# Projection, recurrence and attention moved into one block, with later stages' first loads placed over arrays that are free

### What does this kernel compute?

```python
hn = rms_norm(h, mix_norm[i])
z = hn @ w_in[i]                                  # 2048 x 1024 times 1024 x 3584
zq, zf, zi, zg, dq, dk, dv = jnp.split(z, SPLITS, axis=-1)
o_hgrn = hgrn2_mixer(zq, zf, zi, zg, ...)         # 4 heads, key and value 128 wide
o_diff = diff_attention(dq, dk, dv, ...)          # 4 heads, two causal softmaxes each
mix = jnp.concatenate([o_hgrn, o_diff], axis=-1)
h = h + mix @ w_out[i]
h = h + grouped_moe(rms_norm(h, ffn_norm[i]), ...)
h = h + rms_norm(p[i] @ ple_proj[i], ple_norm[i]) * jax.nn.sigmoid(h @ ple_gate[i])

# recurrence, in chunks:
o = o_inter + jnp.einsum("bhts,bhsv->bhtv", scores, vc)
state = jnp.exp(last)[..., None] * state + jnp.einsum("bhsd,bhsv->bhdv", kc * jnp.exp(last - cum), vc)
# attention, per block of 128 queries:
probs = jax.nn.softmax(jnp.where(mask, scores, MASK_VALUE), axis=-1)
weights = probs[:, :, 0] - lam * probs[:, :, 1]
o = jnp.einsum("bhqk,bhkv->bqhv", weights, v)
```

### What does the change do?

The three stages become one block, so each engine runs on from one stage's instructions to the next one's. The closing waits for stores and the two barriers are gone. In their place stand waits at the head of each engine's next stage: `products_done` (the projection's last results are out of PSUM), `units_done`, and for attention `banks_done` and `arrays_done`. The SBUF arrays are put in another order and are partly shared, so the first loads of the recurrence need only that x, the weights, or the products are done with, beside their own source in HBM. Attention's constants are loaded at tile 9 of the recurrence, its first values at tile 12 and the first head's queries and keys at tiles 12 to 14, into space beyond the recurrence's arrays. The arithmetic stays the same. The diff, cut, without the lines whose indentation alone changes (whole bodies move out by one level; context lines stand as in the new kernel):

```diff
-def project_in(nc, x, mix_norm, w_in, hgrn_lb, q_norm, k_norm, ident_in, resets_in, hgrn_q, hgrn_f, hgrn_k, tok, parts, qkT):
+def place_attention(nc, front, tok, qkT, lam_q1, lam_k1, lam_q2, lam_k2, subln, ident_in, causal_in):
+    at = Place(nc, front.stack, "att", front)
+    with ExitStack() as over:
+        at.stack = over
...
+        front.rec_small = [at.sb("rec_eps", [P, 1]), at.sb("rec_eL", [P, 2, NH])] + [at.sb(n, [P, NH]) for n in ("rec_oss", "rec_oln", "rec_ors")]
+        first_v = at.sb("v0", [P, NT, P])
+        early = [at.sb(n, [P, 2, S], F32R) for n in ("qs0", "khi0", "klo0")]
+        front.pr1 = at.sb("pr1", [P, 3, S])
+        front.o = at.sb("o", [P, NT, P])
+        front.v = [first_v] + [at.sb(f"v{h}", [P, NT, P]) for h in range(1, NH)]
+    with ExitStack() as over:
+        at.stack = over
+        late = [at.sb(n, [P, 2, S], F32R) for n in ("qs1", "khi1", "klo1")]
+        front.pr0 = at.sb("pr0", [P, 4, S])
+        front.wT = at.sb("wT", [P, 2, 4, P])
+        front.osq = at.sb("osq", [P, 4, P])
+    front.qs, front.khi, front.klo = ([early[i], late[i]] for i in range(3))
...
+    def load_constants(sp):
...
+    def load_v(sp, h):
+        sp.dma_start(front.v[h][:], tok[:, 4 * HW + h * P:4 * HW + (h + 1) * P].rearrange("(t p) c -> p t c", p=P)).then_inc(front.v_in[h], 16)
...
+    def load_qk(pool, h, k, cut, sem):
+        dst, r, which, part = ((front.qs, 0, 0, 0), (front.khi, 0, 1, 0), (front.khi, 1, 1, 0), (front.klo, 0, 1, 1),
+                               (front.klo, 1, 1, 1), (front.qs, 1, 0, 1))[k]
+        pool.dma_start(dst[h % 2][r * HD:(r + 1) * HD, :, cut],
+                       qkT[which, part].rearrange("(c d) h s -> d c h s", d=HD)[:, :, h, cut]).then_inc(sem, 16)
...
+    def prepare_constants(dve):
+        dve.memset(front.eps[:], EPS).then_inc(front.eps_set, 1)
+        dve.wait_ge(consts_in, 16 * 7)
...
+def project_in(nc, block, front, x, mix_norm, w_in, hgrn_lb, q_norm, k_norm, ident_in, resets_in, hgrn_q, hgrn_f, hgrn_k, tok, parts, qkT):
 
@@ -159,5 +228,13 @@
 
     with ExitStack() as stack:
-        at = Place(nc, stack, "in")
+        at = Place(nc, stack, "in", front)
+        xs = at.sb("xs", [P, 2, D])
+        xn = at.sb("xn", [P, D])
+        xT = at.sb("xT", [P, KD, GW])
+        wraw = at.sb("wraw", [P, RAW, KD // 2, HW])
+        hhi = at.sb("hhi", [P, KD, GW], F32R)
+        hlo = at.sb("hlo", [P, KD, GW], F32R)
+        whi = at.sb("whi", [P, 2, KD, HW], F32R)
+        wlo = at.sb("wlo", [P, 2, KD, HW], F32R)
         ident = at.sb("ident", [P, P])
         gain = at.sb("gain", [P, KD])
...
@@ -231,4 +300,52 @@
             return sum(16 for n in range(e % NST, e + 1, NST) if n not in item_of)
 
+        def all_stored(eng):
+
+            for k in range(NST):
+                eng.wait_ge(stored[k], times_stored(max(e for e in range(len(turned)) if e % NST == k)))
+            for k in range(2):
+                eng.wait_ge(qk_out[k], 32 * len(item_at) // 2)
+            eng.wait_ge(a["parts_out"], 16 * NU)
+
+        def x_done(eng):
+
+            eng.wait_ge(xT_ps, 2 * NT)
+            eng.wait_ge(xn_ok, NT)
+            eng.wait_ge(hi_ok, NT)
+            eng.wait_ge(lo_ok, NT)
+
+        def weights_done(eng):
+
+            eng.wait_ge(whi_ok, 2 * NG * NSL)
+            eng.wait_ge(wlo_ok, 2 * NG * NSL)
+
+        def decayed_out(eng, t):
+
+            eng.wait_ge(a["parts_out"], 16 * NH * (t // GT + 1))
+
+        def rows_out(eng, t, name):
+
+            s = [n for _, _, n in SLICES].index(name)
+            is_stored(eng, t // GT, s, t % GT, 0)
+
+        def products_done(eng):
+
+            eng.wait_ge(mm_ok, total)
+            eng.wait_ge(c["qT_ps"], len(item_at))
+            eng.wait_ge(out_ok, nv)
+            eng.wait_ge(out_ok2, na)
+            eng.wait_ge(c["qhi_ok"], len(item_at))
+            eng.wait_ge(c["qlo_ok"], len(item_at))
+
+        def units_done(eng):
+
+            eng.wait_ge(a["qB_ok"], NU)
+            eng.wait_ge(a["kB_ok"], NU)
+            eng.wait_ge(a["qH_ok"], NHV * NU)
+            eng.wait_ge(a["kH_ok"], NHV * NU)
+
+        front.all_stored, front.x_done, front.weights_done, front.decayed_out = all_stored, x_done, weights_done, decayed_out
+        front.rows_out, front.products_done, front.units_done = rows_out, products_done, units_done
+
         def slot_free(eng, e):
 
@@ -258,5 +375,4 @@
                 eng.wait_ge(out_ok2, acount[n, part])
 
-        with nc.Block(no_gpsimd_drain=True) as block:
         @block.sync
         def _(sp):
@@ -384,9 +500,4 @@
                 for u, p in phases.get(n, []):
                     phase(u, p)
-                for k in range(NST):
-                    pool.wait_ge(stored[k], times_stored(max(e for e in range(len(turned)) if e % NST == k)))
-                    if k < 2:
-                        pool.wait_ge(qk_out[k], 32 * len(item_at) // 2)
-                pool.wait_ge(a["parts_out"], 16 * NU)
 
         @block.scalar
...
 
 
-def recurrence(nc, parts, tok, out_norm, ident_in, masks_in, mix):
...
@@ -786,11 +895,33 @@
             return qk[:, t % 3, :, NARR * P + i:NARR * P + i + 1]
 
+        def rec_stored(eng):
+
+            for b in range(2):
+                eng.wait_ge(stored[b], 16 * NT // 2)
+
+        def banks_done(eng):
+
+            done(eng, "lv_ok", NT - 1, LV, LV)
+            for name in ("kDT_ok", "state_ok", "osq_ok", "on_ok"):
+                done(eng, name, NT - 1)
+
+        def arrays_done(eng):
+
+            for name in ("o_ps", "state_ok", "o_ok", "gg_ok"):
+                done(eng, name, NT - 1)
+
+        front.rec_stored, front.banks_done, front.arrays_done = rec_stored, banks_done, arrays_done
+
         def has(t):
             return 0 <= t < NT
 
-        with nc.Block(no_gpsimd_drain=True) as block:
         @block.sync
         def _(sp):
             def load_qk(t):
+                front.decayed_out(sp, t)
+                if t == 1:
+                    front.weights_done(sp)
+                if t == 2:
+                    front.products_done(sp)
                 if t >= 3:
                     done(sp, "lv_ps", t - 3, LV, LV)
@@ -800,4 +931,5 @@
 
             def load_v(t):
+                front.rows_out(sp, t, "zi")
                 if t >= 2:
                     done(sp, "o_ps", t - 2)
@@ -805,8 +937,10 @@
 
             def load_g(t):
+                front.rows_out(sp, t, "zg")
                 if t >= 2:
                     done(sp, "gg_ok", t - 2)
                 sp.dma_start(g[:, t % 2].rearrange("p h c -> p (h c)"), tok[t * P:(t + 1) * P, HW:2 * HW]).then_inc(g_in[t % 2], 16)
 
+            front.x_done(sp)
             sp.dma_start(ident[:], ident_in).then_inc(ident_in_, 16)
             load_qk(0)
@@ -821,7 +955,14 @@
                 if has(t + 1):
                     load_v(t + 1)
+                if t == 9:
+                    front.load_constants(sp)
+                if t == 12:
+                    front.all_stored(sp)
+                    front.load_v(sp, 0)
 
         @block.gpsimd
         def _(pool):
+            front.products_done(pool)
+            front.units_done(pool)
             pool.memset(sT[:], 0.0).then_inc(init, 1)
             pool.memset(state[:, 1], 0.0).then_inc(init, 1)
@@ -844,10 +985,14 @@
                 if has(t - 2):
                     store(t - 2)
-                for b in range(2):
-                    pool.wait_ge(stored[b], 16 * NT // 2)
+                if t == 2:
+                    front.all_stored(pool)
+                if 12 <= t < 15:
+                    for k in (range(6), range(3), range(3, 6))[t - 12]:
+                        front.load_qk(pool, 0, k, slice(0, CK) if t == 12 else slice(CK, S), front.qk_first if t == 12 else front.qk_in[0])
 
         @block.scalar
         def _(act):
             act.preload_act_table_set("natural_log_exp_and_others")
+            front.products_done(act)
             act.wait_ge(init, 3)
 
@@ -893,4 +1038,5 @@
         @block.vector
         def _(dve):
+            front.products_done(dve)
             dve.wait_ge(consts_in, 16)
             dve.wait_ge(init, 3)
@@ -948,4 +1094,6 @@
             to_and_from_state(0)
             for t in range(NT + 2):
+                if t == 14:
+                    front.prepare_constants(dve)
                 if has(t):
                     take_level(t, 0)
@@ -967,4 +1115,5 @@
         @block.tensor
         def _(pe):
+            front.products_done(pe)
             pe.wait_ge(ident_in_, 16)
             pe.wait_ge(init, 3)
...
 
-def attention(nc, tok, qkT, lam_q1, lam_k1, lam_q2, lam_k2, subln, ident_in, causal_in, mix):
...
@@ -1120,17 +1233,8 @@
                              o[:, m % 4 * 4:m % 4 * 4 + 4, :]).then_inc(stored[m % 4], 16)
 
-                def load_v(h):
-                    sp.dma_start(v[:, h], tok[:, 4 * HW + h * P:4 * HW + (h + 1) * P].rearrange("(t p) c -> p t c", p=P)).then_inc(v_in[h], 16)
-
```

(228 more changed lines are left out.)

1646 lines of the change are left out of this document (737 added, 909 removed).

### Where does the old version spend its time?

One profiled execution on the slowest core, in us unless ns is written; L12 is line 12 of the kernel. 1 busy time (PEld: TensorE's weight loads), 2 busy tenths in 40 slices (PEclk: granted clock), 3 DMA queues, 4 the chain that ended last, 5 costly groups with the idle time before them and its releaser, 6 DMA issues.

```text
span 2749.4 us, 40172 instructions
## 1 busy us (share of the span) xinstructions
PE 2493.7 (91%) x12868; PEld 2089.1 (76%) x12868; DVE 1922.6 (70%) x2764; ACT 1655.1 (60%) x2799; POOL 707.3 (26%) x693
## 2 busy tenths in 40 slices
PE   6999999997587498898699969999999999997998
PEld 5887887886476377777588857888888888886886
DVE  3475756647367398888524468999999999995542
ACT  4757667565122377787522228888888888884441
POOL 0243334335211365565300010000000000002332
PEclk9999999998799699999899969999999999999999
DMA  5678686775775835330443353645455666104442
GB/s 181 194 204 261 213 251 232 200 241 165 250 259 177 163 72 115 64 68 9 148 154 131 115 190 108 224 158 214 175 196 201 244 244 239 58 39 161 145 132 91
DMA packets 206728, 459.61 MB, mean 167 GB/s; under 512 B 15744, under 2 KB 76288, under 8 KB 202240
## 3 DMA queue, kind: packets, MB, share of 16 engines
q1 hardware_dynamic: 139040, 291.05, 31.4%
q0 software_dynamic: 67552, 166.82, 20.3%
HBM read 328.25 MB, written 129.57 MB: 167 GB/s over the span
## 4 chain that ended last, share of the span: by engine, by line
PE 47%; issue 1%; DVE 1%; DMA 1%; POOL 0%; SPq 0%; ACT 0%; DVEq 0%; POOLq 0%
PE out_psM L1821 6%; PE moe_psG L2207 3%; PE moe_psG L2209 3%; PE moe_psG L2208 3%; PE moe_psU L2209 3%; PE moe_psU L2208 3%; PE moe_psU L2207 3%; PE moe_psY L2209 3%; PE moe_psY L2208 3%; PE moe_psY L2207 3%; PE ple_psG L2560 2%; PE ple_psG L2562 2%; PE ple_psG L2561 2%; PE moe_psT L2201 1%; PE out_psL L1840 1%
## 5 line engine op out<-in xcount | busy, mean ns | idle before, releaser
L2127 DVE TENSOR_TENSOR moe_wl<-moe_w,keep_wh 128x1024 fp32r<-128x1024 f32 x564 | 656.6, 1222 | 47.8 <-ACT keep_wh L2053 47.4
L2053 ACT ACTIVATE keep_wh<-moe_w 128x1024 fp32r (+1 forms) x564 | 565.4, 1053 | 62.8 <-PE moe_psU L2209 35.3
L1159 POOL TENSOR_SCALAR att_pr<-att_pr,att_coef 128x512 f32<-128x512 f32 (+3 forms) x160 | 236.4, 1489 | 180.6 <-DVE att_coef L1277 114.3
L721 PE MATMUL in_psM<-in_whi,in_hhi 128*128 128x512 f32 x640 | 256.4, 401 | 8.1 <-DVE in_wlo L562 6.1
L721 PE MATMUL in_psM<-in_whi,in_hlo 128*128 128x512 f32 x640 | 252.1, 394 | 0.0
L721 PE MATMUL in_psM<-in_wlo,in_hhi 128*128 128x512 f32 x640 | 251.9, 394 | 0.0
L562 DVE TENSOR_TENSOR in_wlo<-in_wraw,in_whi 128x2048 fp32r<-128x2048 f32 (+1 forms) x64 | 146.8, 2294 | 126.8 <-ACT in_whi L428 126.8
L1182 ACT ACTIVATE att_pr<-att_psS,att_nm 128x512 f32<-128x512 f32 (+3 forms) x320 | 196.4, 620 | 49.5 <-DVE att_nm L1254 46.7
L1254 DVE TENSOR_REDUCE att_nm<-att_psS 128x2 f32<-128x1024 f32 (+3 forms) x160 | 169.9, 1062 | 66.8 <-PE att_psS L1353 33.2
L1352 PE MATMUL att_psS<-att_khi,att_qs 128*128 128x512 f32 (+3 forms) x320 | 141.5, 442 | 56.0 <-ACT att_pr L1182 35.4
L1378 PE MATMUL att_psO<-att_v,att_wT 128*128 128x128 f32 x1088 | 151.5, 282 | 27.0 <-DMA att_v<-tok 17.8
(11 more groups left out here) (329 smaller groups left out, 6191.7 us busy)
## 6 DMA issues: line engine op xcount, KB each, us to landing
in_wraw<-w_in SPq DMA_DIRECT2D x48, 1024.0 KB, 6.9
moe_w<-w_gate SPq DMA_DIRECT2D x16, 2048.0 KB, 10.5
moe_w<-w_up SPq DMA_DIRECT2D x16, 2048.0 KB, 15.3
moe_w<-w_down SPq DMA_DIRECT2D x16, 2048.0 KB, 21.1
decayed<-in_o POOLq DMA_DIRECT2D x16, 1796.0 KB, 8.6
rec_qk<-decayed SPq DMA_DIRECT2D x16, 1796.0 KB, 8.2
y_rows<-moe_y POOLq DMA_DIRECT2D x47, 512.0 KB, 4.3
tok<-in_st POOLq DMA_DIRECT2D x48, 256.0 KB, 4.6
```

The lines of the kernel that those rows point to most:

```text
L721: last = pe.matmul(out_, l, r, start=(k == 0 and i == 0), stop=(k == KD - 1 and i == 2))
L1159: pool.tensor_scalar(pr1[:, G % 3, cut], pr1[:, G % 3, cut], coef[:, G % 2, 1, j:j + 1], None, ALU.mult).then_inc(scaled, 1)
L2053: act.activation(wh[:, ring(t, n)], raw(n, slot), ACT.Copy).then_inc(wh_ok, 1)
L2127: dve.tensor_tensor(wl[:, ring(t, n)], raw(n, slot), wh[:, ring(t, n)].bitcast(F32), ALU.subtract).then_inc(wl_ok, 1)
```

### How long did it take before?

| what | before |
|---|---|
| time, median of 3 (range) | 2747.92 us (2744.64 to 2749.78) |
| profiled execution: time, span | 2751.12 us, 2749.4 us |
| busy: TensorE, VectorE, ScalarE, GpSimd | 91%, 70%, 60%, 26% |
| last projection matmul starts | 694.7 us |
| recurrence: first and last matmul start | 719.8, 890.7 us |
| attention: first score matmul, last start | 911.0, 1321.1 us |
| TensorE idle for the loads of `rec_qk` | 33.7 us in 3 waits |
| granted clock, 700 to 720 us and 900 to 940 us | 0.50 |
| granted clock, 740 to 890 us and 940 to 1000 us | 1.00 |
| TensorE busy of 10 us: 730-740, 740-750, 920-930, 930-940 | 6.48, 7.94, 0.00, 3.97 |

### What did the forecast say?

The bound was taken to be the two borders between stages (closing stores, barrier, first load from an empty start), with TensorE waiting. 14 + 34 - 6 = 42 us gained gives 2706 us, range 2693 to 2719.

### Faster or slower?

New time over old: 0.9897, so faster.

| what | before | after |
|---|---|---|
| time, median of 4 (range) | 2748.85 us (2744.64 to 2750.70) | 2720.91 us (2717.73 to 2722.86) |
| ratio (95% interval) | | 0.9897 (0.9886 to 0.9909) |
| profiled execution: time, span | 2751.12, 2749.4 us | 2717.73, 2716.0 us |

The change makes the kernel 27.9 us faster (25.0 to 31.3 us by the interval of the ratio), where 42 us were forecast, and the time lies 2 us above the forecast range. The two profiled executions differ by 33.4 us, more than the medians: that of before was slower than each of the four timed runs of its kernel, that of after was the fastest of its four.

The account below looks back on a forecast made before the run.

Parts of the forecast that it names:

- the first border: Between projection and recurrence: first tiles loaded during the last projection slice bring TensorE back at about 709.2 us, 10.6 us gained.
- the second border: Between the last recurrence output and attention's first scores: 16.5 us gained when constants and first keys are there.
- The early waits inside the recurrence: Recurrence's first tiles: of 9.0 us of TensorE load waits behind the first, 3.5 us gained, tile 2 still loading late.
- The charge for contention at the end of the recurrence: Recurrence tiles 12 to 15: early loads share the transfer engines with the tiles' own, 6 us of stalls charged.
- The wait for attention's values: Attention's start: TensorE stands for values issued together with the head's remaining keys; 17.8 us gained by loading ahead.
- the stages behind kept their pace: Attention and the stages behind it work on at their old pace, so nothing gives the gain back.

### Why the gain was smaller than forecast

**The main cause of the gain** is that attention's first values, queries and keys are loaded during the recurrence. With these loads put back behind the recurrence and everything else kept, the kernel took 2739.4 us against 2751.2 us for the kernel before run beside it; the change as a whole gives 27.9 us. Of the gain, then, 11.7 us remain without them, and about 16 us hang on them (the two gains come from two series of runs, each against its own kernel before). Removing the barriers and the closing waits, with no stage loading ahead except attention's constants, gave 7.4 us (4.1 to 9.6).

**The step that failed** is the first border: 10.6 us were forecast there and none came, which is the main cause of the missing gain. The forecast took the projection's end as fixed, TensorE coming back 10.6 us earlier (at 709.2 instead of 719.8 us) because the recurrence's first tiles would be loaded during the last projection slice. The recurrence starts at 719.8 us in both traces. The reason is that the early loads are not free for the projection: it reuses its staging buffers only when its stores have landed. With 4.2 MB of loads for the recurrence issued from 667.5 us on, ScalarE's wait for such a store grew from 5.86 to 15.76 us, and the last projection matmul started at 705.3 instead of 694.7 us. In the window from 680 to 690 us TensorE's work fell from 9.18 to 2.96 us and the granted clock from 1.00 to 0.75, between its two levels of 1.2 and 2.4 GHz. Holding these loads back until the projection's products were out brought the wait to 6.12 us and the last matmul to 695.6 us; holding back about half brought 11.40 us and, corrected for the run's offset of 3.2 us, 700.9 us. Two more kernels agree: with attention's loads undone and these kept, wait and last matmul were 16.60 and 705.0 us, with both undone 5.98 and 694.4 us. The forecast had weighed this very contention at the second border and not at the first.

The Trainium skill (DMA: Bandwidth & Descriptors, Issuing engines are not separate DMA queues) says that transfers started by the sync engine and by GpSimd run on the same 16 transfer engines and interleave. The trace agrees: the recurrence's loads are the sync engine's, the share of transfer engines busy in 670 to 680 us rose from 0.73 to 1.05, and the stores that landed late were GpSimd's.

**The 10.6 us were not there to be had by delaying the loads either.** With all of them held back, GpSimd's memsets ended at 709.8 us, near the forecast's 709.2 us for TensorE, but TensorE had the first load, issued at 705.5 us, only at 715.4 us, and a wait of 3.79 us for values followed. So the forecast had left out the other side too: the load's own time, from issue to TensorE's start 7.4 us before the change and 9.9 us here (8.3 us with attention's loads undone too), with the transfer share at 1.11 and 1.15 from 710 to 730 us. The first output matmul with values came at 732.8 us, against 731.4 us with all loads early and 737.0 us before the change. Time: 2722.6 us, 28.6 us under its kernel before by the medians and 25.6 us by the ratio of 0.9907 (interval 0.9889 to 0.9925), not to be told from the change's 0.9897. Whether the loads delay the projection or the recurrence waits for them, 4 to 6 us are gained up to that matmul: 5.6 and 5.0 us in the two kernels with all of them early, 4.2 and 5.7 us in the two with none. Whether a common bound fixes this sum or two different ones happen to come out alike isn't shown. In the changed kernel the recurrence starts behind the late projection and GpSimd's memsets and waits for no load, and the transfer engines are only 0.36 busy at 690 to 700 us, so it isn't plain bandwidth over the whole stretch.

**The early waits inside the recurrence** were forecast to shrink by 3.5 us, out of 9.0 us that TensorE was said to wait for the tiles' queries and keys behind its first wait. That reading of the trace of before is wrong. Of the 33.7 us in the table of before, 24.7 us are TensorE's one wait, and the other 9.0 us (6.45 and 2.55 us) are ScalarE's. TensorE's only later wait for a load was one of 3.52 us for tile 1's values. Two rows of before, then the row of after that answers to the second:

```profile
727.64 0.42 ACT L860 ACTIVATE rec_kD<-rec_qk 128x256 f32<-128x256 f32 x1 [2.55 <-DMA rec_qk<-decayed]
...
734.92 1.87 PE L996 MATMUL rec_psU<-rec_v,rec_kDT 128*128 128x128 f32 x8 [3.52 <-DMA rec_v<-tok]
```

```profile
730.20 1.12 PE L1145 MATMUL rec_psU<-rec_v,rec_kDT 128*128 128x128 f32 x8
```

Between the first recurrence matmul and the first output matmul with values 5.6 us went: the 3.52 us of that wait, and about 2 us in matmuls at a higher granted clock (0.87 and 1.00 in the windows from 720 and 730 us, 0.76 and 0.83 before). So the term of 3.5 us came close by luck and not by its mechanism.

**The charge for contention at the end of the recurrence** was forecast at 6 us for tiles 12 to 15. It was 9.6 us: from the first to the last output matmul the recurrence took 153.8 us before and 163.4 us after. With attention's early loads undone it took 154.0 us. Nearly all of it lies in the last tiles: from the first output matmul of tile 12 to that of tile 15 it was 37.7 us instead of 28.3 us, and 28.3 us again in both kernels without attention's early loads, which shows that the charge is theirs. (The kernel without any early loads took 156.8 us for the whole recurrence, 3 us more than before, but lost them behind tiles 0 and 9.) Two waits for values, 4.83 and 3.72 us, are 8.55 us of it. The matmuls behind a wait ran slower, at a granted clock of 0.86 and 0.83 in the windows from 870 and 880 us (1.00 before the change): eight of them took 2.05 us instead of 1.13 us. Whether it is attention's values ahead in the sync engine's queue or its queries and keys from GpSimd that hold up tile 14 was not separated.

**The second border** came out as forecast. TensorE stood 20.2 us between the last recurrence output and the first score before, 3.3 us after: 16.9 us, forecast 16.5 us. The wait for attention's values, 17.8 us, is gone, and from first to last score attention takes 390.1 instead of 410.1 us: 20.0 us, forecast 17.8 us. Behind attention's last score the kernels took 1428.3 and 1427.8 us, so the stages behind kept their pace, as forecast.

The changes in the two traces, added up: 0 at the first border, -5.6, +9.6, -16.9 and -20.0, together -32.9 us where the forecast's terms were -10.6, -3.5, +6, -16.5 and -17.8, or -42.4 us. The first term alone is more than the whole difference of 9.5 us. The other 5 us between the traces and the medians (27.9 us) is the spread from run to run of either kernel, about 6 us, and is put down to no stage.

### What carries over to other kernels?

Before a load is moved ahead into another stage, look at what that stage waits for there: if it waits for its own stores to give buffers back, the load can lengthen exactly that wait, as it did here from 5.86 to 15.76 us, even where the transfer share (0.73 and 0.37 here) seems to leave room. Loading ahead paid here at the second border (about 16 us net), though it cost the hosting stage 9.4 us there. At the first border it is open: nothing that the runs can tell with attention's loads early (27.9 us gained with, 28.6 us without), and 4.4 us with attention's loads late (2739.4 against 2743.8 us, ranges overlapping). Removing the barriers without moving loads gave only 7.4 us here; the loads' own time is the term to go for.

### What did the runs show of the hardware?

The landing time of a load varied with what else was under way: the recurrence's 256 KB loads of values took 2.6 us (median) in the last tiles with nothing beside them but the recurrence's own transfers, and 10.9 us beside attention's 7 MB. At the end of the projection the delay grew with the bytes set ahead: 0, 2.2 and 4.2 MB of early loads gave store waits of 6.12, 11.40 and 15.76 us, an estimate of some 2.3 us for each MB ((15.76 - 6.12) / 4.2).
